# First norm by token tiles, rope tables beside the first weight unit, and the GLA gate by heads inside the scan

### What does this kernel compute?

```python
def rms_norm(x, w):
    return x * lax.rsqrt(jnp.mean(x * x, axis=-1, keepdims=True) + NORM_EPS) * w
...
h = rms_norm(x, norm_mix_w[0])               # x is 512 x 1024
u = h @ w_in[0] + b_in[0]                    # aq, ak, av come first; rope turns aq and ak
...
def gla_mixer(hc, hx, ...):                  # hc: 256 context tokens, hx: 512 tokens
    q, k, v, gate, rf, rb = split_last(h @ w_in, sizes)     # gate is 1024 wide, 4 heads of 256
    oc, sf, sb = gla_bidirectional(qc, kc, vc, gfc, gbc, s0, s0)    # states of the context
    ox, _, _ = gla_bidirectional(qx, kx, vx, gfx, gbx, sf, sb)      # the scan
    return (rms_norm_2(o, o_norm_g) * jax.nn.silu(gate)) @ w_out
...
x = x + gx * yx
return rms_norm_2(x, final_g)
```

### What was edited?

At the start, `x` is normed tile by tile: VectorE multiplies a token tile by a broadcast gain row, then its scale, its transposes and its split follow before the next tiles are all in. The loads of weight units 0 and 1 are issued among those of `x`. The split of unit 0 stands ahead of tile 2, and the rope tables and one column transpose stand between the splits of tiles 2 and 3. The slab that held the norm gains goes.

At the end, the gate is made by heads (256 columns, one weight unit each): heads 0 and 1 beside the context states, four context half-steps for each gate tile, heads 2 and 3 at eight places of the scan's order. So that `hx` stays, `gla_o` is laid over `x`, the residual is stored to HBM and loaded again later, and `Qt`, `A`, `Qh`, `Kt`, `Kd` move to spent parts of `gla_v`, of the decays and of `gla_k`. The SiLU stands at the last "times" step of the last head.

```diff
 def sp_setup(self, q):
     q.e.dma_start(self.cst[:, 0:C_ATT], ...)
     for t in range(XT):
+        if t == 2:
+            self.sp_weight(q, 0)
         q.e.dma_start(self.x[:, t, :], ...)
+    self.sp_weight(q, 1)
     q.e.dma_start(self.cst[:, C_ATT:], ...)
 def pool_setup(self, q):
+    self.pool_gain_row(q, ("mix", 0), self.ins["norm_mix_w"][0])
...
 def act_mix_norm(self, q, l):
+    if l == 0:
+        for t in range(XT):
+            if t == 2:
+                self.act_split(q)
+            self.act_tile_norm(q, st, t, (self.S.setup_load, ("x", t)))
+    self.act_tile_norm_end(q, st)
 def dve_mix_norm(self, q, l):
+    if l == 0:
+        for t in range(XT):
+            if t == 2:
+                self.dve_split(q)
...
+            q.e.tensor_tensor(self.gained[t % 2][:, :], self.x[:, t, :], self.gain_row[:, :], ALU.mult).then_inc(*S.dve.of((st, t)))
+            if t == XT - 1:
+                self.dve_columns(q, 0)
+            self.dve_tile_norm(q, st, t)
+    self.dve_tile_norm_end(q, st)
 def dve_tile_norm_end(self, q, st):
     for t in range(XT - 2, XT):
+        if st == ("mix", 0) and t == XT - 1:
+            self.dve_columns(q, 1)
+            self.dve_rope_tables(q)
         for half in range(2):
             self.dve_tile_lower(q, st, t, half)
 def pe_mix_norm(self, q, l):
+    for t in range(2 if l else 0, 3):
+        if l == 0 and t == 2:
+            self.pe_columns(q, 0)
+        self.pe_tile_norm(q, ("mix", l), t)
+    if l == 0:
+        self.pe_columns(q, 1)
...
+def sp_keep_x(self, q):
+    for t in range(XT):
+        q.wait_ge(S.added, ("mla", 1, t))
+        q.e.dma_start(self.x_kept[t * P:(t + 1) * P, :], self.x[:, t, :]).then_inc(*S.out_store.of(("kept", t)))
+def sp_take_x(self, q):                      # issued ahead of the load of gla_o1.0
+    q.wait_ge(S.product, ("unit", self.unit_at[f"gla_g{GH - 1}"]))
+    for t in self.LATE:
+        q.wait_ge(S.out_store, ("kept", t))
+        q.e.dma_start(self.x_again[:, t, :], self.x_kept[t * P:(t + 1) * P, :]).then_inc(*S.setup_load.of(("again", t)))
...
+GATE_BESIDE_CONTEXT = [(h, t) for h in range(2) for t in range(XT)]
+GATE_IN_SCAN = {at: (h, t) for at, (h, t) in zip((6, 16, 26, 40, 60, 84, 108, 132), [(h, t) for h in range(2, GH) for t in range(XT)])}
+def pe_gate_tile(self, q, h, t, b):          # 8 feature tiles x 3 matmuls of 256 columns
...
+def act_gate_tile(self, q, h, t, b):
+    if t == 0:
+        self.act_split(q)
+    q.wait_ge(*self.made(("gla_g", h), t))
+    q.e.activation(self.g_gate[:, t, h * GDV:(h + 1) * GDV], self.ps[:, b, 0:GDV], ACT.Copy).then_inc(*self.S.gla_gate.of((h, t)))
+def dve_gate_tile(self, q, h, t):
+    if t == 0:
+        self.dve_split(q)
...
 def act_scan(self, q):
+            if step == "gate":
+                self.act_gate_tile(q, h, n, b)
             elif step == "decay":
-                q.wait_ge(S.product, ("unit", self.unit_at["gla_g1.1"]))
+                q.wait_ge(S.state_product, (GH - 1, 1, XT))
...
             elif step == "times":
...
+                if (h, n) == (GH - 1, len(self.CHUNKS) - 1):
+                    self.act_gate_silu(q)
             elif step == "keys":
-                if (h, n) == (GH - 1, 0):
-                    self.act_gate_silu(q)
...
-    run((self.pe_context_states(q), 2), (self.pe_gla_gate(q), 1))
+    run((self.pe_gla_gate(q), 1), (self.pe_context_states(q), 4))
```

More of the change, by code:

```diff
@@ L394, in __init__ @@
         self.tiny = place("tiny", [P, 256])
+        self.x_at = (self.at + 31) // 32 * 32
         self.x = place("x_residual", [P, XT, DM])
@@ L411, in kept_tiles @@
         self.end = self.at = 229344 - 2048
-        self.slab = [place("row_slab0", [P, P])]
         self.rope_work = place("rope_work", [P, 6, XT, 8])
@@ L416, in kept_tiles @@
         self.at = self.base + 2 * DM * 4
-        self.slab += [place(f"row_slab{i}", [P, P]) for i in (1, 2)]
+        self.slab = [place(f"row_slab{i}", [P, P]) for i in range(2)]
     def layer_tiles(self):
@@ L572, in gla_tiles @@
         self.ref = place("gla_reference", [P, 2, GH * T, GC // GB])
[L574 to L580, removed]
+        self.o = self.view("gla_o", [P, XT, DM], self.x_at)
+        self.x_again = self.view("x_again", [P, XT, DM], self.hx_at)
+        spare = self.gv[:, XT:T, :].rearrange("p t n -> p (t n)").rearrange("p (h b n) -> p h b n", h=GH, b=GC // GB)
+        self.Qt = [spare[:, h, :, :] for h in range(GH)]
+        self.A = [[self.cum[0][:, h, XT + i, 0:P] for i in range(2)] for h in range(GH)]
+        self.Qh = [[self.cum[1][:, h, XT + i, 0:P] for i in range(2)] for h in range(GH)]
+        self.Kt = [self.gk[:, h, SEQ:SEQ + P] for h in range(GH)]
         for h in range(GH):
-            self.Kd[h].append(spare[:, 2, h, :])
-        assert self.at <= self.base
+            self.Kd[h].append(self.gk[:, h, SEQ + P:SEQ + 2 * P])
         self.at = end
@@ L598, in __init__ @@
         self.mod_rows = nc.dram_tensor("modulation_rows", (DEPTH, 2, 3 * DM), F32, kind="Internal").ap()
+        self.x_kept = nc.dram_tensor("residual_kept", (SEQ, DM), F32, kind="Internal").ap()
         self.plan = sum((self.layer_plan(l) for l in range(DEPTH)), []) + self.second_plan()
@@ L657, in second_plan @@
         plan += self.units("gla_q", w, 0)
-        for g in range(2):
-            plan += self.units(f"gla_g{g}", w, 2048 + 512 * g)
+        for h in range(GH):
+            plan += self.units(f"gla_g{h}", w, 2048 + GDV * h, GDV, per=8)
         for g in range(2):
@@ L678, in sp_weights, with sp_weight @@
     def sp_weights(self, q):
[L679 to L688, removed]
+        for i in range(2, len(self.plan)):
+            q.wait_ge(self.S.w_lo, i - 2)
+            if i == self.unit_at["gla_k.1"]:
+                self.sp_keep_x(q)
+            if i == self.unit_at["gla_o1.0"]:
+                self.sp_take_x(q)
+            self.sp_weight(q, i)
+    def sp_weight(self, q, i):
+        src, staged = self.plan[i][1], self.staged(i)
+        if len(src.shape) == 4:
+            staged = staged.rearrange("p k (r n) -> p k r n", r=GH)
+            for k in range(src.shape[1]):
+                q.e.dma_start(staged[:, k, :, :], src[:, k, :, :]).then_inc(*self.S.w_load.together(i))
+        else:
+            q.e.dma_start(staged, src).then_inc(*self.S.w_load.of(i))
+    def sp_keep_x(self, q):
+        S = self.S
+        for t in range(XT):
+            q.wait_ge(S.added, ("mla", 1, t))
+            q.e.dma_start(self.x_kept[t * P:(t + 1) * P, :], self.x[:, t, :]).then_inc(*S.out_store.of(("kept", t)))
+    def sp_take_x(self, q):
+        S = self.S
+        q.wait_ge(S.product, ("unit", self.unit_at[f"gla_g{GH - 1}"]))
+        for t in self.LATE:
+            q.wait_ge(S.out_store, ("kept", t))
+            q.e.dma_start(self.x_again[:, t, :], self.x_kept[t * P:(t + 1) * P, :]).then_inc(*S.setup_load.of(("again", t)))
     def act_split(self, q):
@@ L835, in pool_tile_gains, with act_tile_norm @@
             q.e.tensor_tensor(self.gained[t % 2][:, :], self.x[:, t, :], self.gain_row[:, :], ALU.mult).then_inc(*S.gained.of((st, t)))
-    def act_tile_norm(self, q, st, t, added):
+    def act_tile_norm(self, q, st, t, ready):
         S, r = self.S, self.tiny[:, t:t + 1]
-        self.act_square(q, st, t, self.x[:, t, :], self.mlp_junk, (S.added, added(t)))
+        self.act_square(q, st, t, self.x[:, t, :], self.mlp_junk, ready)
         if t >= 2:
@@ L855, in act_tile_norm_end @@
         for t in range(XT - 2, XT):
+            if st == ("mix", 0) and t == XT - 1:
+                self.act_rope_tables(q)
             for half in range(2):
@@ L887, in pe_tile_norm @@
             q.wait_ge(S.diag, (st, t))
-            q.wait_ge(S.gained, (st, t))
+            q.wait_ge(S.dve if st == ("mix", 0) else S.gained, (st, t))
             self.pe_bank(q, b)
@@ L1059, in slab_rows @@
         return [
-            [D("norm_mix_w", slice(0, DEPTH)), D("norm_mlp_w", slice(0, DEPTH))],
             [D("gla_b_gf_2", 0), D("gla_b_gb_2", 0), D("b_in", 0, slice(COL_MQ, COL_MV)), D("b_in", 1, slice(COL_MQ, COL_MV)),
@@ L1064, in slab_rows @@
              D("mla_q_norm_2", 0), D("mla_kv_norm_2", 0), D("c_2", 0), D("c_ctx_2"), D("gla_o_norm_2", 0)]]
-    SLAB_AT = ((NORM_MIX, 32), (GLA_B, B_GATE - GLA_B), (B_GATE, COLS_END - B_GATE))
+    SLAB_AT = ((GLA_B, B_GATE - GLA_B), (B_GATE, COLS_END - B_GATE))
     def sp_setup(self, q):
@@ L1160, in act_mix_norm @@
     def act_mix_norm(self, q, l):
-        if l:
-            self.act_tile_norm_end(q, ("mix", l))
-            return
-        S, st = self.S, ("mix", l)
[L1165 to L1180, removed]
-                q.wait_ge(S.setup_load, ("x", t))
[L1182 to L1189, removed]
@@ L1191, in pe_mix_norm, with dve_mix_norm @@
-    def pe_mix_norm(self, q, l):
[L1192 to L1195, removed]
+        st = ("mix", l)
+        if l == 0:
[4 more added lines that the diff above has]
+        self.act_tile_norm_end(q, st)
```

(104 more changed lines are left out.)

### What did one profiled run look like?

The page is one execution under the profiler, slowest core; times in us unless marked ns, Lnnn a source line. Parts: engine busy times, 40 slices in busy tenths (PEclk is TensorE's granted clock), DMA queues, the critical chain, the costliest instruction groups (busy, mean ns, idle before and its releaser), DMA issues.

```text
span 2515.9 us, 31448 instructions
## 1 busy us (share of the span) xinstructions
PE 2389.2 (95%) x12615; PEld 1918.6 (76%) x12615; DVE 1280.3 (51%) x2577; ACT 1015.1 (40%) x1841; POOL 347.7 (14%) x411
## 2 busy tenths in 40 slices
PE   7999999999999999999999999999999989999767
PEld 6767777887777867777887777788778777788546
DVE  4364665443343545466543343633666665552584
ACT  3344323432232344433342322443555553373662
POOL 1011000100000102200100000400323343001230
PEclk9999999999999999999999999999999999999889
DMA  4222222333433222222243344321000103122001
GB/s 161 77 67 66 77 92 84 109 118 134 154 115 121 76 90 71 72 83 76 84 142 133 118 151 148 100 73 36 19 19 1 35 18 112 40 91 71 32 10 51
DMA packets 104866, 209.38 MB, mean 83 GB/s; under 512 B 11226, under 2 KB 18281, under 8 KB 104593
## 3 DMA queue, kind: packets, MB, share of 16 engines
q1 hardware_dynamic: 92736, 168.31, 20.2%
q0 software_dynamic: 11984, 39.06, 4.8%
HBM read 205.21 MB, written 2.15 MB: 82 GB/s over the span
## 4 chain that ended last, share of the span: by engine, by line
PE 81%; DVE 10%; ACT 5%; issue 2%; DMA 1%; POOL 1%; SPq 0%; DVEq 0%; ACTq 0%; POOLq 0%
PE ps L740 23%; PE ps L742 22%; PE ps L741 22%; DVE w_lo L713 2%; PE ps L2620 2%; PE ps L2641 2%; PE ps L2042 1%; PE ps L2492 1%; PE ps L1324 1%; PE ps L1346 1%; ACT w_hi L702 1%; PE ps L1697 1%; PE ps L1334 1%; PE ps L910 1%; ACT gla_Qt L3263 1%
## 5 line engine op out<-in xcount | busy, mean ns | idle before, releaser
L713 DVE TENSOR_TENSOR w_lo<-w_stage,w_hi 128x1024 fp32r<-128x1024 f32 (+4 forms) x328 | 378.0, 1194 | 528.3 <-ACT w_hi L702 526.1
L702 ACT ACTIVATE w_hi<-w_stage 128x1024 fp32r<-128x1024 f32 (+4 forms) x328 | 313.5, 1004 | 447.6 <-PE ps L742 447.6
L740 PE MATMUL ps<-hx_hi,w_hi 128*128 128x512 f32 (+2 forms) x1080 | 428.3, 397 | 2.7 <-DVE hx_lo L875 2.7
L741 PE MATMUL ps<-hx_lo,w_hi 128*128 128x512 f32 (+2 forms) x1080 | 416.3, 385 | 0.0
L742 PE MATMUL ps<-hx_hi,w_lo 128*128 128x512 f32 (+2 forms) x1080 | 416.0, 385 | 0.0
L740 PEld LDWEIGHTS ps<-hx_hi,w_hi 128*128 128x128 f32 (+1 forms) x1080 | 202.2, 187 | 59.2 <-issue 18.9
L742 PEld LDWEIGHTS ps<-hx_hi,w_lo 128*128 128x128 f32 (+1 forms) x1080 | 202.3, 187 | 42.8
L741 PEld LDWEIGHTS ps<-hx_lo,w_hi 128*128 128x128 f32 (+1 forms) x1080 | 202.6, 188 | 40.9 <-issue 1.4
L740 PE MATMUL ps<-w_hi,hx_hi 128*128 128x512 f32 (+1 forms) x512 | 206.6, 404 | 0.0
L740 PE MATMUL ps<-w_hi,hidden_hi 128*128 128x512 f32 x512 | 202.3, 395 | 0.0
L742 PE MATMUL ps<-w_hi,hidden_lo 128*128 128x512 f32 x512 | 199.6, 390 | 0.0
(11 more groups left out here) (477 smaller groups left out, 4184.4 us busy)
## 6 DMA issues: line engine op xcount, KB each, us to landing
w_stage<-in_w_ff SPq DMA_DIRECT2D x64, 1024.0 KB, 5.4
w_stage<-in_w_in SPq DMA_DIRECT2D x44, 1024.0 KB, 5.0
ada_stage<-in_ada_w POOLq DMA_DIRECT2D x24, 1024.0 KB, 5.6
w_stage<-in_gla_w_in SPq DMA_DIRECT2D x12, 1024.0 KB, 5.0
w_stage<-in_w_out SPq DMA_DIRECT2D x8, 1024.0 KB, 5.1
w_stage<-in_mla_w_in SPq DMA_DIRECT2D x6, 1024.0 KB, 5.2
w_stage<-in_w_proj_att SPq DMA_DIRECT2D x4, 1024.0 KB, 5.0
w_stage<-in_w_proj_mlstm SPq DMA_DIRECT2D x4, 1024.0 KB, 5.1
```

The lines of the kernel that those rows point to most:

```text
L702: q.e.activation(hi[:, k, :], self.staged(i)[:, k, :], ACT.Copy).then_inc(*S.w_hi.of(part))
L713: q.e.tensor_tensor(lo[:, k, :], self.staged(i)[:, k, :], hi[:, k, :].bitcast(F32), ALU.subtract).then_inc(*S.w_lo.of(part))
L740: e.matmul(out, a[0], b[0], start=start, stop=False)
L741: e.matmul(out, a[0], b[1], start=False, stop=False)
```

### What were the times without the change?

| what | value |
|---|---|
| time, median of 3 runs | 2520.93 us (2519.66 to 2521.38) |
| the profiled execution: time, span | 2517.73 us, 2515.9 us |
| PE busy | 2389.2 us (95%) |
| DVE, ACT, POOL busy | 1280.3 us (51%), 1015.1 us (40%), 347.7 us (14%) |
| mean granted TensorE clock | 0.984 |

### What did the forecast say?

The prediction took the kernel as TensorE-bound except at its two ends. From 2521 us it took 9 for the start and 10 for the GLA layer: 2502 us, 8 times in 10 between 2493 and 2513.

### What happened to the run time?

The edit saved 0.56% of the run time.

The changed kernel took 2506.05 us (median of 4 runs, 2504.78 to 2509.02) beside 2520.44 us for the kernel before (median of 4): 14.4 us less, ratio 0.9944, 95% interval 0.9927 to 0.9962. It is faster by 14.4 us where 19 were forecast, and inside the forecast range. The profiled execution has a span of 2502.8 us, 13.1 less than before.

A forecast was written before the change was run, and what follows sets the result against it.

The forecast's parts named there:

- The start, forecast at 9 us: Kernel start: with x normed by tiles the first product starts near 18.5 us, not 29.15; of 10.5 us, 9 kept.
- The step that missed is the clock: Kernel start: from the first product TensorE has work, at first at the lower clock and with short waits for later tiles.
- The context stage, forecast to lose 16 us: GLA context stage: half the gate, 96 matmuls or 21 us, leaves a full TensorE; 16 us of it saved.
- the states' chain: GLA context stage: the chain of context states then shows, so 16 of the 21 us leaving are saved.
- The SiLU moved to the scan's end, forecast at about 4 us net: GLA scan: SiLU's 3.89 us, with two table loads, leave its first part and return as about 2 us at the end.
- In all the scan and its end grow by about 6: GLA scan: TensorE gaps take gate tiles; splits and copies add about 7 us to ScalarE, splits 5 to VectorE; growth about 6.
- The strongest other way: Scan's chain cannot hide gate tiles: 21 us return with 9 more, start gains only 4; about 2531 us; slower given 0.06.
- The residual's store and reload: GLA layer: the residual's reload from HBM was said to have slack; no time was charged for it.

### Why the forecast had the right sign and was too large

The 14.4 us come from two moves: the first norm by token tiles, which lets the first product start 9.65 us earlier, and the SiLU's way out of the head of the scan, 3.4 us net in the trace. With both, and no gate tile in the scan, the kernel took 2506.33 us where the changed one took 2506.05. The forecast was too large because it let the scan hide most of the gate tiles, which it did not.

**The start, forecast at 9 us: the size was right, one step was not.** The first product waited for a norm that needed all of `x`; by tiles it starts at 19.5 us and not at 29.15 (forecast 18.5). It is 1 us late because the first weight unit landed at 11.53, VectorE split it until 15.0, and tile 2's gain and transposes came behind that. The lead is 9.8 us at the third weight unit and 8.6 when the GLA queries are done. With the new start alone the kernel took 2514.12 us beside 2521.21, 7.1 less (interval of the ratio 0.9959 to 0.998). This is the largest cause of the measured 14.4 us by the traces (8.6 of 13.1); the SiLU's place, below, is the other. By the times of the two runs alone, 7.1 and 6.1 us, they cannot be ranked.

The step that missed is the clock: the forecast had the first products run at the lower one, as they did before (granted clock 0.51 from 29.1 to 33.5 us, after 4.4 us in which TensorE had only short work). After, TensorE was without work for 1.2 us ahead of the third tile's transposes, and the clock is 1.00 from 19.4 us on. That gives back about 2 us, an estimate: ten matmuls that started 0.43 us apart start 0.23 apart. The last tile's transposes, 1.8 us, now stand among the products. So 9.65 + 2 - 1.8 makes the lead of 9.8.

**The context stage, forecast to lose 16 us: it lost 19.0.** Half the gate's matmuls left a stage in which TensorE is full at full clock (busy for 46.95 of 47.00 us before and 33.06 of 34.00 after, at clock 1.00), and the states' chain, for which the forecast kept 5 us back, showed less.

**The SiLU moved to the scan's end, forecast at about 4 us net: right.** Alone it took the kernel before from 2521.21 to 2515.13 us, 6.1 less (interval of the ratio 0.9968 to 0.9987), with 5.3 us off the scan and 1.9 back at its end in the trace. ScalarE held the head of the scan: in the chain of waits before, its two table loads of 1.28 us and 3.89 us of SiLU follow each other from 2359.19 to 2365.68, and 5.3 of these 6.5 us were saved. The Trainium skill, "ScalarE: Activation LUTs", section "What ACT_TABLE_LOAD costs", adds a drain of about 1.38 us to each load of 1283 ns. This case's trace differs: with the SiLU moved alone, the load that starts at 2437.20 us is followed by SiLU at 2438.50, so a switch cost its 1.28 us and no drain.

**"In all the scan and its end grow by about 6": this step failed.** From its first product of queries and exponentials to the output's first product with the gate, the stretch went from 95.6 to 110.1 us, 14.5 more. Of this miss of 8.5 us, the 3.0 that the context stage lost beyond the forecast hid a part. As the SiLU's move takes 3.4 off, the eight gate tiles added some 18 to 19. With all of them put back beside the context the scan fell by 19.1 us, the context stage grew by 20.9, and the kernel took 2506.33 us: the same as with them in the scan. Placing half the gate in the scan, the change's largest piece, netted nothing that the medians show (0.3 us; 1.8 between the two traces, and the same code differed by 1.5 between two others). What the GLA layer gained, 4.5 us of its 220.8, is for the most part the SiLU's move.

The mistake was to read room from the scan's first 24 us, where TensorE was busy for 14.43. That stretch held the SiLU's stall: with the SiLU moved alone TensorE was busy for 17.65 of the first 24. TensorE's waits over the whole scan before (2345 to 2446 us), by what it waited for (us in total, times, longest), were:

```profile
PE ps L3064 <- POOL gla_Kd L3058: 8.9, 7, 3.5
PE ps L3064 <- POOL gla_v L3058: 7.2, 7, 1.8
PE ps L3244 <- POOL gla_v L3298: 4.9, 1, 4.9
PE ps L3236 <- DVE gla_Kt L3319: 4.3, 5, 1.6
PE ps L3244 <- POOL gla_Qh L3298: 0.4, 1, 0.4
```

That is 25.7 us, of which 4.9 was the one long wait at the SiLU. How little of this the tiles filled is seen by the scan from its first to its last product of queries and exponentials, in five traces:

| kernel | scan, us | TensorE busy | idle | granted clock |
|---|---|---|---|---|
| before | 91.2 | 67.0 | 24.2 | 0.85 |
| changed, no gate tile in the scan | 84.6 | 64.6 | 20.0 | 0.90 |
| changed, eight gate tiles in it | 103.7 | 85.6 | 18.1 | 0.92 |
| with one feature tile of eight multiplied in these tiles | 93.5 | 70.3 | 23.2 | 0.84 |
| with the scan's first weight split thinned | 101.3 | 85.8 | 15.5 | 0.92 |

The eight tiles brought 21 us of TensorE work and filled 1.9 us of its idle time. TensorE takes its work in program order, so a tile put where the scan's next product is ready delays that product, and ScalarE's and VectorE's next steps, by the tile's length: they then give TensorE their results later, and its waits stay. The Trainium skill, "TensorE: Matmul & The Clock Gate", section "The mechanism", states that matmuls start and end strictly in order. The trace agrees: the scan's product behind the second tile, whose operands VectorE had made by 2331.6 us at the latest, waits out all 24 of the tile's matmuls, 4.2 us, and starts at 2336.80.

The splits have a part in it. With 20 us of the tiles' matmuls taken out and the splits and copies kept, the scan lost 10.2 us and stayed 8.9 longer than without tiles. By the table these 8.9 are 3.2 us of idle time more, and 5.7 of busy time; the 21 matmuls more account for 2.5 at 0.12 us, and the rest is put down to the lower clock (0.84 against 0.90), which no run tried by itself. With the first of the scan's two splits thinned, and the matmuls whole, the scan lost 2.4 us, all of it idle time. What the second split and the eight copies cost was not tried.

**The strongest other way, all 21 us of gate returning with 9 more:** 19.1 us returned, splits and bank waits included, where this had 30 in all; the moved tiles and banks showed no cost of their own, and the start kept more than the 4 us that this left it.

**The residual's store and reload: no cost is seen.** From the output's first product to the end it is 70.8 us before and after.

The pieces of the trace: 8.6 (start) + 3.4 (SiLU) + about 1 (gate in the scan) make the 13.1 us between the spans. Kernels with the same code parted by 3.3 to 3.4 us ahead of the GLA layer and by 1.5 within it, so the lead is known to no better than the one and the two small parts to no better than the other.

### What carries over to other kernels?

Before filling a serial stage's gaps with another stage's matmuls, look at TensorE's waits over the whole stage by cause, and at whether the stage's own next product is ready where the new work goes. Here there were 25.7 us of waits, ends of a chain through four engines; 21 us of work put in front of the chain's products filled under 2 us of idle time and lengthened the scan by 19.1. An activation function from another table in the middle of a stage that ScalarE bounds cost 5.3 of its 6.5 us here, two table loads included; moved alone to the end it gave 3.4 us net, of the 4.5 that the GLA layer gained. At a program's start, look for what the first product needs of each input, and load and norm just that first.

### What did the runs show of the hardware?

- In the changed kernel TensorE was busy for 0.69 of the 5 us from 2324 to 2329 us, and the granted clock was 0.50 from 2329.0 to 2335.5. The second gate tile's matmuls started 0.21 us apart, with 0.12 for its last ones: 4.2 us for a tile that takes 2.9 at clock 1.00. With that split thinned TensorE was busy for 0.95 of the 3 us from 2327 to 2330, and the clock was 0.50 from 2330 to 2335.7 all the same: the fall did not hang on the whole split.
- Over the scan the clock was 0.92 with the eight tiles and 0.84 with their matmuls thinned.
- Kernels with the same code ahead of the GLA layer reached it at times up to 5.5 us apart (2285.1, 2286.0, 2286.5, 2289.4 and 2290.6 us with the new start; 2295.1 and 2297.6 with the old), most of it parting behind 1615 us, ahead of the GLA layer. A part's worth is better read from the length of its own stretch than from the span, and even that differed by 1.5 us (220.8 and 222.3) for the same GLA code.
